# Nine edits at the seams of a two-layer diffusion trunk: PSUM banks, VectorE's order in the joint stage, spread norm parts, a down projection that ends chunk by chunk, and a store in five parts

## The chip, the cores and the metric

The kernel runs on the 8 NeuronCores of one Trainium2 chip. No core waits for another. The metric is the device time of the slowest core in microseconds (us); lower is better. TensorE (PE) multiplies matrices into the eight PSUM banks, VectorE (DVE) and ScalarE (ACT) do the elementwise work, GpSimd (POOL) and SyncE (SP) issue DMA transfers. Each engine runs its own instructions in order and waits on semaphores.

## The reference

Two transformer layers work on two request groups with the same weights: prompts (context tokens, 16 x 256) and samples (latent tokens, 2 x 2048). Cut to what matters here:

```python
def trunk(x, cond, W, ...):
    for l in range(2):
        sh1, sc1, g1, sh2, sc2, g2 = split(silu(cond) @ w_mod[l] + b_mod[l], 6)   # modulation
        h = rmsnorm(x, g_mix_norm[l]) * (1 + sc1) + sh1
        o = even_mixer(h) if l == 0 else odd_mixer(h)     # attention, with output projection
        x = x + g1 * o
        h = rmsnorm(x, g_ffn_norm[l]) * (1 + sc2) + sh2
        gate, val = split(h @ w_up[l], 2)                 # 1024 -> 2 x 2816
        x = x + g2 * ((silu(conv3(gate)) * val) @ w_down[l])
    return rmsnorm(x, g_final)
```

Layer 0 has two attentions side by side (grouped-query and latent), layer 1 a windowed one with a sink logit. Prompts read only themselves; samples read their own keys and cached context keys.

## The kernel before

Each core has two prompts (512 tokens, `xTp`) and 512 sample tokens with 130 more on either side (772, `xTs`, in two chunks of 386 columns; 514 in two of 257 in layer 1). Activations lie transposed: 1024 channels are 8 blocks of 128 partitions, tokens are columns.

Everything is written out by hand: one list of instructions for each engine, with semaphores between them. The PSUM banks are given out by `ring()`, a shared counter modulo 8 (`ring(5)` modulo 5), and `hold(b)`: a tile's matmuls (`room`) wait until the last holder of the same bank has been read. So the place in the ring decides for whom a tile waits.

The stages, in order: prompt projections of layer 0 (`p_tensor`, `p_scalar`, `p_vector`), among them key blocks `hkb`, value tiles `hvb` and the last projections `hn`, `hpq`; the prompts' attention (`pair_attention`, scores in banks 0 to 3, sums in 4 to 7); sums of squares for the samples' first norm (`NW`) and four blocks of modulation (`mods`), then the prompts' output projection (`project_out`); the samples' keys and queries; the samples' attention in layer 0 with 16 units of 20 key tiles (`copy_out` empties the two banks of sums of a unit, and the next unit's first value matmul waits for that); output projection, up and down projection (`ffn_up`, `ffn_down`) for three chunks: prompts, and two of samples; layer 1's input projections; a joint stage; the windowed attention with the prompts' up projection woven in; the prompts' down projection in two parts around the samples' output projection; the samples' up and down projection; the final norm and the store (`final`).

`beside(u, ti)` puts the prompts' second norm of layer 0 (`h2_part`: a multiply and an add per channel block, on DVE) into unit 5 of the samples' attention. DVE has no wait there that ties it to the tiles, so it does them as soon as it has finished the copies of unit 4.

`add_out` serves all output and down projections. Per tile: PE multiplies, DVE adds the gated result into `x` (line 1151), ACT squares it (`square_part`, line 443), PE sums the squares over channels by a matmul with ones (`sum_part`, line 450), `lag` tiles later. After the eighth channel block of a chunk, `norm_rstd` takes Ln and Exp (lines 459 and 461) into `N.rs` and so frees the norm's bank. `norm_apply` then multiplies on DVE (line 484, a ring of three buffers `tm`) and scales and shifts on ACT (line 490). `ffn_down` of layer 0 has 24 tiles: channel block m outside, three chunks inside; weights come in two buffers `wdn`.

The joint stage (`prompt_attention`, called with `q_pe`, `q_act`, `q_dve`) interleaves the prompts' attention of layer 1 with the samples' query projections. In each step t, PE does scores of tile t, a query projection (line 2003), the swap matmul for the rotary turn (line 1240) and the value matmuls of tile t - 2; ACT does the exponentials (line 849), the gain of turn t + 2 (`gain_act`, line 1235, which waits until turn t is complete: `rp_done`) and, in every second step, `pa_fin` (Ln at line 838, Exp at 840); DVE does the turn t + 1 (`s1_turn`: two products, lines 2042 and 2043, and an add, 2049), then in every second step the copies of the unit's two sums (line 867), or the scaling of the last unit (`pa_scale`, lines 876 and 877).

## Time and profile before

| | |
|---|---|
| median of 3 runs | 1356.53 us (1356.48 to 1356.64) |
| the profiled execution | 1357.14 us, span 1356.1 us |
| spans of the eight cores | 1347.0 to 1356.1 us |
| PE, ACT, DVE busy | 1161.6, 779.9, 719.9 us |
| chain that ended last | PE 72%, DVE 10%, issue 7%, ACT 6%, DMA 3% |

A row of the timeline or of the chain begins with its start in us from the span's start and its duration. `xN` counts instructions merged in one row; brackets give the idle time of the engine just before, and what ended it. `ps` is PSUM, `xTs<-ps` is an instruction that writes xTs from PSUM. DMA rows give the issue; the DMA view gives the time to landing.

### The profile page before, as it was taken

Reading aid. Unit: us, or ns where it says so; the run is one execution under the profiler, and the core shown is the slowest. Engines: PE = TensorE matmul, PEld = TensorE weight load, DVE = VectorE, ACT = ScalarE, POOL = GpSimd, SP = SyncE. Lnnn points to the kernel's source line nnn. Section 1 sums busy time; section 2 is a strip of 40 time slices with the busy share of each in tenths; the row PEclk is TensorE's granted clock in tenths of the full one; section 3 lists DMA queues with packets and bytes.
Section 4 is the critical chain, followed back from the end, with each engine's and each line's share of the span. In section 5 each row is a group of like instructions: output and inputs, shape, how many; then the busy total and the mean of one; then the engine's idle time right before and its main releaser. Section 6 shows DMA issues by size and latency. Waiting matters only on the chain.

```text
span 1356.1 us, 24741 instructions; the slowest of 8 cores (1347.0 to 1356.1 us)
## 1 busy us (share of the span) xinstructions
PE 1161.6 (86%) x7414; PEld 654.7 (48%) x7479; DVE 719.9 (53%) x1276; ACT 779.9 (58%) x1310; POOL 118.2 (9%) x187
## 2 busy tenths in 40 slices
PE   2677778689889999899999999988678999898995
PEld 1333344235545555445555555546444554547862
DVE  0368455562463433467666621176666888437742
ACT  2466557659988999564343311177676666334421
POOL 1040000030000000000000000000001121101100
PEclk8787888789999999999999999989898999999998
DMA  9992302245533743254333062650102565808911
GB/s 180 190 193 58 80 16 71 86 96 93 95 64 63 125 78 64 36 102 79 63 63 63 17 116 48 105 109 2 27 18 46 95 94 94 144 1 168 156 21 62
DMA packets 31851, 111.23 MB, mean 82 GB/s; under 512 B 5104, under 2 KB 8592, under 8 KB 30448
## 3 DMA queue, kind: packets, MB, share of 16 engines
q0 software_dynamic: 22752, 86.29, 38.1%
q1 hardware_dynamic: 8976, 23.35, 5.6%
q8 instruction: 71, 1.16, 0.3%
q14 instruction: 52, 0.43, 0.1%
HBM read 188.44 MB, written 5.83 MB: 143 GB/s over the span
## 4 chain that ended last, share of the span: by engine, by line
PE 72%; DVE 10%; issue 7%; ACT 6%; DMA 3%; POOL 0%; DVEq 0%; ACTq 0%; POOLq 0%
PE ps L1762 18%; PE ps L1838 12%; PE ps L927 9%; PE ps L943 9%; PE ps L2158 5%; PE ps L1269 4%; PE ps L1180 3%; DMA wkv<-w_kv 3%; PE ps L621 2%; PE ps L1939 1%; PE ps L450 1%; PE ps L1240 1%; ACT pt L979 1%; DVE ot L1017 1%; PE ps L2003 1%
## 5 line engine op out<-in xcount | busy, mean ns | idle before, releaser
L979 ACT ACTIVATE pt<-ps 128x772 bf16<-128x772 f32 (+7 forms) x480 | 320.2, 754 | 61.5 <-PE ps L943 59.4
L1762 PE MATMUL ps<-h2s,wup 128*128 128x387 bf16 (+3 forms) x1408 | 199.0, 301 | 5.1 <-DMA wup<-w_up_r 2.2
L1762 PEld LDWEIGHTS ps<-h2s,wup 128*128 128x128 bf16 x1408 | 136.8, 97 | 66.4 <-issue 7.2
L1775 ACT ACTIVATE ct<-ps,consts 128x386 f32<-128x386 f32 (+2 forms) x110 | 71.3, 649 | 138.0 <-PE ps L1762 99.8
L1800 DVE SCALAR_TENSOR_TENSOR ct<-ps,consts,ct 128x256 f32<-128x256 f32 (+3 forms) x110 | 64.9, 590 | 72.1 <-ACT ct L1775 72.1
L1838 PE MATMUL ps<-actT,wdn 128*128 128x386 bf16 (+1 forms) x520 | 97.5, 343 | 0.4
L1017 DVE COPY ot<-ps 128x394 f32<-128x394 f32 x32 | 16.7, 563 | 146.6 <-PE ps L927 146.6
L2158 PE MATMUL ps<-h2p,wup 128*128 128x512 bf16 x337 | 88.4, 388 | 5.1 <-DVE ct L2180 3.6
L443 ACT ACTIVATE sqr<-xTs 128x386 bf16<-128x386 f32 (+2 forms) x56 | 28.3, 510 | 111.9 <-DVE xTs L1151 111.9
L1151 DVE SCALAR_TENSOR_TENSOR xTs<-ps,mod,xTs 128x386 f32<-128x386 f32 (+2 forms) x56 | 33.4, 599 | 105.6 <-PE ps L1838 81.3
L927 PE MATMUL ps<-pt,Va 128*128 128x386 bf16 (+1 forms) x320 | 79.9, 332 | 10.2 <-DVE ot L1017 9.1
L927 PE MATMUL ps<-pt,Vb 128*128 128x386 bf16 (+1 forms) x320 | 78.3, 326 | 9.1 <-DVE ot L1017 8.7
L1762 PE MATMUL ps<-h2p,wup 128*128 128x512 bf16 x334 | 77.6, 379 | 1.1 <-issue 0.2
L943 PE MATMUL ps<-QbT,KbT 96*128 96x386 bf16 x320 | 78.1, 325 | 0.3 <-issue 0.2
L1838 PEld LDWEIGHTS ps<-actT,wdn 128*128 128x128 bf16 x528 | 51.2, 97 | 44.4
L450 PE MATMUL ps<-sqr,onesb 128*128 128x512 bf16 (+3 forms) x119 | 42.4, 366 | 35.2 <-ACT sqr L443 33.9
L1803 DVE SCALAR_TENSOR_TENSOR ct<-ps,consts,ct 128x256 f32<-128x256 f32 (+3 forms) x110 | 65.0, 591 | 11.5
L443 ACT ACTIVATE sqr<-xTp 128x512 bf16<-128x512 f32 x40 | 24.2, 625 | 80.4 <-DVE xTp L1151 73.0
L1684 POOL DMA_DIRECT2D wup<-w_up_r x66 | 35.7, 543 | 383.0 <-PE ps L1762 266.3
L1780 ACT ACTIVATE ct<-ct 128x386 f32<-128x386 f32 (+2 forms) x110 | 54.1, 492 | 7.2 <-DVE ct L1803 7.0
L1762 PEld LDWEIGHTS ps<-h2p,wup 128*128 128x128 bf16 x352 | 34.3, 98 | 39.7 <-issue 0.2
L943 PE MATMUL ps<-QaT,KaT 128*128 128x386 bf16 x160 | 52.5, 328 | 0.7 <-ACT Vb L1555 0.4
(267 smaller groups left out, 2014.9 us busy)
## 6 DMA issues: line engine op xcount, KB each, us to landing
wup<-w_up_r POOLq DMA_DIRECT2D x66, 512.0 KB, 6.3
wa<-w_mod POOLq DMA_DIRECT2D x36, 512.0 KB, 5.7
wdn<-w_down_r POOLq DMA_DIRECT2D x8, 704.0 KB, 7.5
wdx<-w_down_r POOLq DMA_DIRECT2D x8, 704.0 KB, 14.1
wm<-w_mod POOLq DMA_DIRECT2D x8, 512.0 KB, 15.5
woute<-w_out_e POOLq DMA_DIRECT2D x2, 2048.0 KB, 24.1
xTs<-xc SPq DMA_DIRECT2D x2, 1544.0 KB, 25.4
wino<-w_in_o POOLq DMA_DIRECT2D x1, 2560.0 KB, 18.9
```

The costliest lines, as they stand in the source:

```text
L450: T.matmul(banks[N.h.b][:, 0:N.n], onesb[:], sqr[g % 4][:, 0:N.n], start=(c == 0), stop=(c == 7)).then_inc(n_mm.sem, n_mm.one())
L927: ins = T.matmul(banks[un["acc"][half].b][:, c0:c1], v_, pt[(un["t0"] + tt) % npt][:nk, half, c0:c1], start=first, stop=last_)
L943: ins = T.matmul(banks[h.b + half][:nk, c0:c1], k_, q_, start=True, stop=True)
L979: A.activation(pt[t % npt][:nk, :, a:b], ps[:nk, h.b:h.b + 2, a:b], AF.Exp, scale=un["scale"]).then_inc(h.empty, 1)
L1269: ins = T.matmul(banks[h.b][0:rows, 0:n], w[:, kc, c0:c0 + rows], hsrc[:, kc, hoff:hoff + n], start=(kc == 0), stop=(kc == 7))
L1762: ins = T.matmul(banks[h.b][:, 0:c1 - c0], wup[q % 4][:, kc, w0:w0 + 128], U["h"][:, kc, c0:c1], start=(kc == 0), stop=(kc == 7))
L1775: A.activation(ct[i % 4][:, 0:v1 - v0], banks[hg.b][:, s_:s_ + v1 - v0], AF.Identity, bias=cb[:, jj:jj + 1], scale=cw[:, jj, 1:2]).then_in ...
L1780: A.activation(ct[(i - 1) % 4][:, 0:v1 - v0], ct[(i - 1) % 4][:, 0:v1 - v0], AF.Silu).then_inc(ff_silu.sem, ff_silu.one())
L1800: V.scalar_tensor_tensor(c_[:, :, lo:n], lg, cw[:, jj, 0:1], c_[:, :, lo:n], ALU.mult, ALU.add).then_inc(own_dve.sem, own_dve.one())
L1803: V.scalar_tensor_tensor(c_[:, :, 0:hi], rg, cw[:, jj, 2:3], c_[:, :, 0:hi], ALU.mult, ALU.add).then_inc(ff_c2.sem, ff_c2.one())
L1838: ins = T.matmul(banks[h.b][:, 0:ch["n"]], w[:, jj, :], ch["act"][:, jj, ch["off"]:ch["off"] + ch["n"]], start=(jj == 0), stop=(jj == NJ - 1))
L2158: ins = T.matmul(banks[h.b], wup[q % 4][:, kc, 128 * what:128 * what + 128], h2p[:, kc, :], start=(kc == 0), stop=(kc == 7))
```

## The change

1. Six turns of the ring are skipped ahead of `hvb`: value tiles move from banks 0 to 3 to banks 6, 7, 0, 1, and the last projections from 4, 5, 6, 7, 0, 1 to 2, 3, 4, 5, 6, 7.
2. Four modulation blocks go into one bank (5) and ahead of the norm sums `NW`, which go to banks 4 and 3; the output projection behind them takes banks 0, 1, 2, 6, 7 and its norm bank 4. DVE gets a wait for the 16 norm sums ahead of a memset.
3. `h2_part` c is done in unit 3 + c of the samples' attention instead of all eight in unit 5.
4. The joint stage's copies of sums go behind the turn's first product (`between`) instead of behind the whole turn.
5. The first down projection goes through blocks 0 to 5 as before, then does 6 and 7 chunk by chunk. The prompts' next norm is applied inside it (`early`), behind tile 20. Weights come in three buffers; the first three loads go behind the load of `band` in POOL's queue.
6. Each `add_out` begins on ACT with a small Ln.
7. The sum of the last square of the prompts' first two down tiles in layer 1 goes behind the first tile of the next projection (`keep`, `carry`).
8. The last output is stored in five parts (2, 2, 2, 1, 1 channel blocks), by SP and ACT in turn, instead of two of 4.
9. `rp0` keeps its place in SBUF longer.

```diff
+        for _ in range(6):
+            ring()
         hvb = [hold(ring()) for t in range(4)]
...
             def pa_vector():
-                for t in range(n + lag + 2):
-                    if t <= n:
-                        fill[2](t)
-                    q = t - lag
+                def pa_copy(q):
                     if 0 <= q < n and tiles[q][1] == 1:
                         u = tiles[q][0]
                         V.wait_ge(hp_pv.sem, base_pv + q + 1)
...
+                for t in range(n + lag + 2):
+                    if t <= n:
+                        fill[2](t, lambda: pa_copy(t - lag))
+                    else:
+                        pa_copy(t - lag)
...
+        hm = hold(5, by=mod_add, at=12, told=False)
+        for k in range(8, 12):
+            mod_pe(k, hm, 4 * (k - 8))
+        V.wait_ge(mod_mm.sem, 12)
+        for k in range(8, 12):
+            mod_dve(k, banks[5][:, 4 * (k - 8):4 * (k - 8) + 4])
...
-            N = Norm(lambda c, a=a, b=b: xTs[:, c, a:b], b - a, bank=ring())
+            N = Norm(lambda c, a=a, b=b: xTs[:, c, a:b], b - a, bank=(4, 3)[ci])
...
-        mods(8, 12)
...
+                    if i == 0:
+                        flush_sums()
                     if i >= lag and due[i - lag][1] is not None:
                         sum_part(due[i - lag][1], due[i - lag][0])
-                for m, N in due[len(work) - lag:]:
-                    if N is not None:
-                        sum_part(N, m)
+                carry.extend(d for d in due[len(work) - lag:] if d[1] is not None)
+                if not keep:
+                    flush_sums()
...
+                    if early is not None and i == early[0]:
+                        V.wait_ge(n_rs.sem, early[1].ready)
+                        for c in range(8):
+                            norm_part_dve(early[1], c)
...
+                A.activation(warm[:, plan["warm"]:plan["warm"] + 1], epsb[:, 0:1], AF.Ln)
...
+                    if early is not None and i == early[0]:
+                        for c in range(8):
+                            norm_part_act(early[1], c, *early[2:])
+                        early[1].mul_done = n_mul.n
...
+        V.wait_ge(w_mm.sem, 16)
         V.memset(Va[:, :, 64:128], 1.0).then_inc(s_ones.sem, s_ones.one())
...
-            if u == 5 and ti % 2 == 1 and ti < 16:
-                h2_part(ti // 2)
+            if 3 <= u < 11 and ti == 14:
+                h2_part(u - 3)
...
-                dwork = [(m, ch, hold(ring(5))) for m in range(8) for ch in chunks]
+                order = [(m, ch) for m in range(6) for ch in chunks] + [(m, ch) for ch in chunks for m in (6, 7)]
+                dwork = [(m, ch, hold(ring(5))) for m, ch in order]
...
-                for m in range(2, 8):
-                    h = dwork[(m - 1) * nc_ - 1][2]
+                for m in range(3, 8):
+                    h = dwork[(m - 2) * nc_ - 1][2]
...
+        ff0 = ffn_down(0, acted, chunks, early=(20, NP1, 1, 0, 0, h1p))
...
-        norm_apply(NP1, 1, 0, 0, h1p)
...
             V.tensor_tensor(w2[:, 0:n], banks[t.hp.b][:, 0:n], tab1[:, 1, o:o + n], ALU.mult).then_inc(t.hp.empty, 1)
+            if between is not None:
+                between()
             V.tensor_tensor(w1[:, 0:n], qgf[t.r % 2][:, 0:n], tab1[:, 0, o:o + n], ALU.mult).then_inc(own_dve.sem, own_dve.one())
...
-        ffn_down(1, None, p_chunk, resident=resident, ms=range(2))
+        ffn_down(1, None, p_chunk, resident=resident, ms=range(2), keep=True)
...
-                if c % 4 == 3:
-                    Y.wait_ge(y_done.sem, y_done.n)
+                if c + 1 in ends:
+                    q = ends.index(c + 1)
+                    a, e = c + 1 - parts[q], (Y, A)[q % 2 if len(parts) > 2 else 0]
+                    e.wait_ge(y_done.sem, y_done.n)
...
-        final(NS3, (o_ys, xTs, OWNOFF))
+        final(NS3, (o_ys, xTs, OWNOFF), (2, 2, 2, 1, 1))
```

## Rows read from the trace of the kernel before

**Rows 1.** The cores: span and mean granted TensorE clock, the slowest.

```profile
core 4: 1356.1 us, clock 0.938
```

**Rows 2.** The chain of waits: start, duration, what; copies of line 1017.

```profile
386.01 1.05 DVE ot L1017 x2
...
403.59 1.04 DVE ot L1017 x2
421.68 1.05 DVE ot L1017 x2
...
545.54 1.05 DVE ot L1017 x2
```

**Rows 3.** The timeline, TensorE's first value matmul behind the late copy.

```profile
404.88 0.81 PE L927 MATMUL ps<-pt,Va 128*128 128x394 bf16 x2 [3.31 <-DVE ot L1017]
```

**Rows 4.** Windows: length, busy us (instructions) per engine, granted clock, DMA share, GB/s.

```profile
404.00:422.00 18.00, 17.01 (x112) 9.09 (x112) 5.96 (x12) 13.54 (x19) 1.06 (x2) 0.81 0.32 60
112.50:116.00 3.50, 1.28 (x9) 0.82 (x8) 3.13 (x6) 2.77 (x5) 0.00 (x0) 0.70 0.00 0
938.80:945.20 6.40, 4.82 (x38) 3.57 (x37) 4.84 (x11) 4.66 (x8) 0.00 (x0) 1.00 0.00 0
```

**Rows 5.** The timeline of the joint stage, one of its loops, DVE and ACT.

```profile
939.31 1.28 DVE L867 COPY ct<-ps 128x512 f32<-128x512 f32 x2
939.49 0.39 ACT L1235 ACTIVATE qg<-ps 128x257 f32<-128x257 f32 x1 [0.66 <-DVE QcS L2049]
...
940.74 1.46 ACT L838 ACTIVATE rp<-ct,esink 64x512 f32<-64x512 f32 x2 [0.86 <-DVE ct L867]
...
944.51 0.43 DVE L2042 TENSOR_TENSOR u<-ps,tab 128x257 f32<-128x257 f32 x1
...
945.38 0.43 DVE L2049 TENSOR_TENSOR QcS<-u,u 128x257 bf16<-128x257 f32 x1
945.72 1.28 DVE L867 COPY ct<-ps 128x512 f32<-128x512 f32 x2
```

**Rows 6.** The timeline from the first down projection's last tile to layer 1's projections.

```profile
879.75 3.76 PE L1838 MATMUL ps<-actT,wdn 128*128 128x386 bf16 x22
881.11 1.28 ACT L459 ACT_TABLE_LOAD   x1
...
887.00 5.74 ACT L490 ACTIVATE h1p<-tm,mod,gm 128x512 bf16<-128x512 f32 x8
...
899.86 10.31 PE L1939 MATMUL ps<-h1p,wino 128*128 128x512 bf16 x47
```

**Rows 7.** The timeline from the prompts' key blocks to their attention's start.

```profile
77.78 2.52 DVE L740 CAST Kbp<-ps 64x512 bf16<-64x512 f32 x4
...
79.23 4.04 PE L673 MATMUL ps<-cqp,wuq 128*128 128x512 bf16 x18
...
89.31 3.92 ACT L979 ACTIVATE pt<-ps 128x1024 bf16<-128x1024 f32 x4 [3.61 <-PE ps L943]
```

**Rows 8.** The timeline, start of the prompts' output projection in layer 0.

```profile
126.35 7.42 PE L1180 MATMUL ps<-OTp,woute 128*128 128x512 bf16 x23 [3.06 <-DVE mod L382]
```

**Rows 9.** The timeline of TensorE's sums around layer 1's output projection.

```profile
1165.29 0.38 PE L450 MATMUL ps<-sqr,onesb 128*128 128x512 bf16 x1 [1.57 <-ACT sqr L443]
...
1178.35 0.27 PE L450 MATMUL ps<-sqr,onesb 128*128 128x257 bf16 x1 [0.99 <-ACT sqr L443]
```

**Rows 10.** DMA issues: count, KB each, median us from issue to landing.

```profile
wdn<-w_down_r POOLq DMA_DIRECT2D x8, 704.0 KB, 7.5
...
y_s<-xTs SPq DMA_DIRECT2D x2, 1024.0 KB, 4.8
...
n_ck<-ct SPq DMA_DIRECT2D x1, 256.0 KB, 3.3
```

**Rows 11.** The timeline at the end: table load and final norm.

```profile
1342.99 1.28 ACT L459 ACT_TABLE_LOAD   x1 [0.66 <-PE ps L450]
...
1345.80 5.39 DVE L2322 SCALAR_TENSOR_TENSOR xTs<-xTs,consts,rs 128x512 f32<-128x512 f32 x8 [4.24 <-ACT rs L461]
```

More of the change, by code:

```diff
@@ L414, in build_program @@
         rst = [mem.alloc("rst%d" % i, [512], F32) for i in range(3)]
-        plan = dict(part=0, norm=0, sq=0, rs=0, rp=0)
+        plan = dict(warm=0, part=0, norm=0, sq=0, rs=0, rp=0)
         rs_users = {}
@@ L1124, in build_program, with flush_sums, add_out @@
         mem.free("sqw")
-        mods(8, 12)
         mem.free("Qap", "Qbp", "Kap", "Vap", "Kbp", "Vbp")
-        def add_out(work, mm, l, k, lag=2, after=None):
+        carry = []
+        def flush_sums():
+            for m, N in carry:
+                sum_part(N, m)
+            carry.clear()
+        def add_out(work, mm, l, k, lag=2, early=None, keep=False):
             for m, ch, h in work:
@@ L1152, in ao_vector @@
                                            ).then_inc(h.empty, 1)
-                    if after is not None and i == after[0]:
-                        after[1]()
+                    if early is not None and i == early[0]:
+                        V.wait_ge(n_rs.sem, early[1].ready)
+                        for c in range(8):
+                            norm_part_dve(early[1], c)
             def ao_scalar():
                 done = None
-                for m, ch, h in work:
+                A.activation(warm[:, plan["warm"]:plan["warm"] + 1], epsb[:, 0:1], AF.Ln)
+                plan["warm"] += 1
+                for i, (m, ch, h) in enumerate(work):
                     if ch["norm"] is not None:
@@ L1181, in mm @@
                 ins.then_inc(h.full, 1)
-            work = [(m, ch, hold(ring(5))) for ch in chunks for m in range(8)]
+            work = [(m, ch, hold(on[ring(5)])) for ch in chunks for m in range(8)]
             add_out(work, mm, l, 0)
@@ L1676, in build_program @@
         wup = [mem.alloc("wup%d" % i, [8, 256], BF16) for i in range(4)]
-        wdn = [mem.alloc("wdn%d" % i, [NJ, 128], BF16) for i in range(2)]
+        wdn = [mem.alloc("wdn%d" % i, [NJ, 128], BF16) for i in range(3)]
         vmask = mem.alloc("vmask", [2, HALO], F32, top=True)
@@ L1694, in build_program @@
             up_load(q)
-        for q in range(2):
-            dn_load(q)
         def window(c0, cs, l, k, norms=True, bank0=6):
@@ L1718, in build_program @@
         G.dma_start(out=band[:], in_=d_band).then_inc(ld_band.sem, ld_band.dma())
+        for q in range(3):
+            dn_load(q)
         def ffn_up(l, units, first, actT, q0, resident=()):
@@ L2035, in s1_values_act, with s1_turn @@
                     ins.then_inc(h.empty, 1)
-        def s1_turn(i):
+        def s1_turn(i, between=None):
             c0, o, n, out = tiles[i]
@@ L2085, in build_program @@
         rp = mem.alloc("rp0", [TP], F32)
-        prompt_attention(units, (pp, ct[2:4], [rp], ["pp%d" % i for i in range(4)] + ["rp0"]), (q_pe, q_act, q_dve))
+        prompt_attention(units, (pp, ct[2:4], [rp], ["pp%d" % i for i in range(4)]), (q_pe, q_act, q_dve))
         A.wait_ge(st_new.sem, st_new.n)
@@ L2284, in build_program @@
         NP2.mul_done = n_mul.n
-        mem.free("QcS", "KcS", "VcS", "KcX", "VcX", "band", "th0", "th1", "OTp1", "h2p1")
+        mem.free("rp0", "QcS", "KcS", "VcS", "KcX", "VcX", "band", "th0", "th1", "OTp1", "h2p1")
         h2s = mem.alloc("h2s1", [8, TQ1], BF16)
```

39 lines of the change are left out of this document (21 added, 18 removed).

## The prediction

> **What bounds the kernel now.** I read the cores first: the slowest spans 1356.1 us [rows 1]; its profiled execution took 1357.14 us, 0.6 us above the median of 1356.53. All sums below go by that execution. The chain of waits comes next. It runs almost all the way through TensorE, and leaves it only at seams: where one stage's result has to pass VectorE and ScalarE before TensorE can go on. Every edit aims at such a seam, so I read each in the timeline, with the granted clock by windows, since an idle TensorE also comes back at the low level.
>
> **Layer 0's norm parts (`beside`).** Copies of the attention sums (line 1017) start a unit. They come at 386.01, 403.59 and 421.68, and from there to 545.54 eight times at 15.48 us each [rows 2]. The two units in between took 35.67 us, so 35.67 - 2 x 15.48 = 4.7 us are extra. In the first, sixteen VectorE steps of `h2_part` sit ahead of the copy, and TensorE waits 3.31 us for it [rows 3]. In the next, the clock's mean is 0.81 over 18 us: 18 x 0.19 / 0.5 = 6.8 us at 1.2 GHz [rows 4]. The change puts one part (two steps) into each of eight units. VectorE reaches it right after the unit's copies, with most of the 15.5 us still ahead, so it is hidden. I take -4.7; bounds -4.0 and -4.7.
>
> **Layer 1's joint stage (`pa_copy` inside `s1_turn`).** The present loop of 6.41 us, from copy to copy [rows 5]: copies at 939.31 (1.28 long, to 940.59), ScalarE's Ln at 940.74, then Exp and the two scalings, the turn's first product at 944.51, its last add at 945.38, copies again at 945.72. The change lets the copies start behind the first product, at about 944.85: 0.87 us earlier. TensorE waits on those copies, so at first sight the loop shrinks by 0.87. But look at the gain (line 1235) at 939.49: it waited 0.66 us for the add of that same turn, and stands ahead of Ln in ScalarE's queue. It may only go when the turn is complete (`rp_done`), and now the copies lie before that completion. New order: copies start 0.34 after the first product, take 1.28; second product and add end 0.88 later (the add ends at 945.81, 0.96 behind the start of the second product at about 944.85, which overlaps the copy by 0.08); gain 0.09 later; Ln 0.35 after that. From Ln to Ln: 3.77 (940.74 to 944.51) + 0.34 + 1.28 + 0.88 + 0.09 + 0.35 = 6.71, against 6.41. So +0.30 a unit. Six of eight units have such a gain (`t < 16`). The first starts +0.45, five steps add 1.5, and the seventh, with no gain in front, gives back 0.87: +1.1 us in all. Bounds: -6 (0.87 x 7, if Ln doesn't stand behind the gain) and +3.
>
> **First down projection's tail (order, `early`, Ln warmed).** Now the last block of a 386-column chunk starts at 879.75 and takes 3.76 us; with its norm matmul I count 3.81. It ends at 883.5. ScalarE loads a table at 881.11 (1.28 us), begins the prompt's norm parts only at 887.00 and needs 5.74 for eight; TensorE is through the prompts' projections at 899.86 + 10.31 = 910.17 [rows 6]. In the new order the prompt chunk ends four blocks earlier, at 883.5 - 15.2 = 868.3. VectorE takes block 20's result at 872.3, then waits for the prompt's rstd (Ln and Exp of 512 columns, estimated at 0.7 each by the products' 5.39 / 8 [rows 11]) and multiplies; ScalarE's parts run from about 876.1 to 881.9. Behind this wait are queued: on VectorE the adds of blocks 21 and 22, on ScalarE their squares. TensorE must have block 21's square before the last block: it is idle from 879.9 to 882.5. So 2.6 us are given back. The last block ends at 886.4, its add, square and sum take 1.5, and the projections' first bank is bank 7, which the last chunk's Ln frees: start at 889.0. From there 72 matmuls by 0.219 (10.31 / 47) and 1.9 for the values: 906.7. That is -3.5 if the clock holds. It has fallen after less: over 112.5:116, busy 1.28 of 3.5 us, the mean is 0.70 [rows 4]. One low stretch of 3.4 us costs 1.7. I take one: -1.8; bounds -3.5 and 0. Loads: three `wdn` buffers instead of two, the first three moved on Pool's queue behind `band`. A load lands 7.5 us after issue [rows 10]; these are wanted only after the whole up projection, which hides them, and the matrices 6 and 7, used alternately, are fetched two matrices ahead. Nothing, or 7.5 us once without that cover. The fifth `wup` load now stands behind these three, but is issued only when nine blocks of the up projection are done: nothing.
>
> **Prompts' last projections (six turns of the ring).** Attention's first scores wait for a bank that VectorE frees last; ScalarE stood idle 3.61 us before 89.31, so it was free at 85.7 [rows 7]. With the ring moved, scores need banks freed early. But the value projections now sit in the banks of key blocks 2 and 3. VectorE empties these from 77.78 on, four in 2.52 us: the third at 79.7, where TensorE now starts them, in place of 77.0. Eight matmuls at 0.224 (4.04 / 18) and the eighteen of 4.04 us end at 85.5, not 83.3. ScalarE's last copies end 2.3 later than now, at 88.0, and the first exponential comes at 88.1: -1.2. Bounds: -2.2 (TensorE is warm then, and the first unit runs faster) and 0 (it goes cold in the new wait).
>
> **Modulation and wide norms after that attention.** The output projection waited 3.06 us for VectorE's modulation adds [rows 8]; in banks 6, 7, 0, 1, 2 it can start when attention's last output is there, some 1.2 us earlier. But the modulation now waits for bank 5, the norm sums follow it, and the first output's add stands behind eight norm products on VectorE either way. I take 0, bounds -0.4 and +1.3. The new wait of VectorE (16 norm sums) has the same cover, and the same upper bound.
>
> **Deferred sum, warmed Ln in layer 1.** TensorE waited 1.57 us for the second prompt square, and 0.99 behind a table load [rows 9]. The sum goes behind the output projection's first block, the load into ScalarE's idle time before it: -2.6, bounds -2.6 and -2.0. Seven small activations at 0.2 us (an estimate from nothing shorter than the 0.35 above) lie in ScalarE's idle time.
>
> **End.** A 1.28 us table load stands on the path at 1342.99 [rows 11]: -1.3. There is no further time between it and Ln in this chain. The Trainium skill, "ScalarE: Activation LUTs", What ACT_TABLE_LOAD costs, counts a drain of about 1.38 us with each switch; by it each of the three loads would be worth 2.66, some 4 us more in all. Stores: VectorE's eight products end at 1345.80 + 5.39 = 1351.2, and the last megabyte lands 4.8 later [rows 10, 11]. A 256 KB store lands in 3.3. I take the last one, with others still under way, at 3.1 to 3.8: -1.5; bounds -0.5 and -1.8. The Trainium skill, "DMA: Bandwidth & Descriptors", Issuing engines are not separate DMA queues, speaks against a gain from ScalarE's queue as such; I count only size. `rp0` freed later costs no instruction.
>
> **Sum:** -4.7 + 1.1 - 1.8 - 1.2 + 0 - 2.6 - 1.3 - 1.5 = -12.0; 1357.1 - 12.0 = 1345.1, less the 0.6 to the median: 1344.5 us. Loads at the stages' starts hang on the work before them, so earlier steps shift whole.
>
> **Rivals.** (1) The joint stage gains what the order promises: -6 in place of +1.1, so 1337.4. For: VectorE's copies are what TensorE waits on. Against: ScalarE's order. (2) The seams' gains go back to the clock: the new waits in the down projection and in the prompts' value projections each cost a stretch at 1.2 GHz, tail 0 and first attention 0: 1344.5 + 1.8 + 1.2 = 1347.5, and with the joint stage at +3 1349.4. For: rows 4. (3) Slower: the joint stage goes cold. TensorE is busy 4.82 of 6.40 us there, at full clock [rows 4]. At 1.2 GHz it needs 9.6 a unit, and is then the bound: (9.6 - 6.7) x 6 = 17.6, so 1362. [...] (4) The spread parts aren't hidden: eight units are each late by a bit, together by the same 4.7 us, which gives 1344.5 + 4.7 = 1349.2. Against: each has a unit of 15.5 us to itself.
>
> **Chances.** Forecast 0.62, (1) 0.13, (2) 0.15, (3) 0.04, (4) 0.06. The forecast's own bounds give about 1339 to 1348; with (1) and (2) the range is 1337.0 to 1350.0. 0.2% is 2.7 us, about what a measurement of this kernel can tell from no change; below 1353.8 counts as faster: 0.93, within 0.03, slower 0.04.
>
> **What would show it.** Right: sixteen copies of line 1017 evenly 15.5 apart and no low clock there; in the joint stage the gain behind the add behind the copies, loop 6.7; TensorE idle once, some 2.6 us, before the last down block; no table load late in a stage; span's end about 3.5 us behind the last product. Wrong: a loop of 5.6 in the joint stage, low clock in it, or a seam where TensorE waits as long as before with another releaser.

## The result, and the profile after

The changed kernel takes 1346.76 us (median of 4 runs, 1345.95 to 1349.78) against 1356.51 for the kernel before on the same chip: ratio 0.9933, 95% interval 0.9916 to 0.9949, which is 9.1 us less. The forecast was 1344.5, in a range of 1337.0 to 1350.0. The sign and the range held; the gain came out a quarter smaller than the 12.0 us forecast. In some executions of every version the cores of one die, or of both, are some per cent slower at a lower granted clock; the ratios are taken without them.

The slowest core of eight sets the time, and which one that is changes from run to run. So the table takes the profiled executions apart by stages, from the start of one line's first (or last) instruction to that of another's, and gives the mean over the eight cores, in us. "Final scaling" of the samples means the last of its eight products.

| stretch | before | after | difference | forecast |
|---|---|---|---|---|
| query latents scaled, to first exponential of the first attention | 13.6 | 14.2 | +0.6 | -1.2 |
| on to the first output projection | 36.6 | 35.7 | -0.9 | 0 |
| on to the first latent projection | 19.3 | 21.7 | +2.4 | 0 (bound +1.3) |
| samples' attention, first copy to last | 237.1 | 232.0 | -5.0 | -4.7 |
| first down projection to layer 1's first sample projection | 126.1 | 123.7 | -2.4 | -1.8 |
| layer 1's joint stage, first projection to the windowed attention | 69.1 | 70.5 | +1.4 | +1.1 |
| layer 1's last up projection of the prompts to their final scaling | 66.3 | 64.5 | -1.8 | -2.6 |
| samples' last up projection to their final scaling | 49.4 | 48.1 | -1.3 | -1.3 |
| final scaling to the end | 5.7 | 4.8 | -0.9 | -1.5 |
| everything else | | | -1.1 | 0 |
| whole span | 1351.0 | 1341.9 | -9.1 | -12.0 |

The cores of the profiled execution (1345.95 us; before 1357.14), fastest and slowest, answer to [rows 1]:

```profile
core 1: 1339.7 us, clock 0.957
core 2: 1344.9 us, clock 0.945
```

**Spread norm parts.** The chain of waits, copies of the attention sums (core 2), against [rows 2]:

```profile
387.70 1.05 DVE ot L1023 x2
403.05 1.05 DVE ot L1023 x2
...
542.17 1.05 DVE ot L1023 x2
```

From the second copy to that at 542.17 every unit is 15.3 to 15.6 us long, the last one 14.9; the pair of units that took 35.67 us is gone. A window on the same stretch (length, busy us and instructions of TensorE matmul, weight load, VectorE, ScalarE, GpSimd, then granted clock, DMA share, GB/s) has the clock at 1.00 where [rows 4] had 0.81:

```profile
404.00:422.00 18.00, 16.53 (x136) 9.54 (x137) 9.54 (x19) 16.19 (x23) 1.06 (x2) 1.00 0.35 61
```

**Joint stage.** The timeline of one loop (core 2: start, duration, instruction, idle time before it and what ended it), against [rows 5]:

```profile
924.83 1.05 PE L2032 MATMUL ps<-h1s,wino 128*128 128x257 bf16 x8 [1.05 <-ACT qg L1263]
925.09 0.43 DVE L2071 TENSOR_TENSOR u<-ps,tab 128x257 f32<-128x257 f32 x1
925.43 1.28 DVE L867 COPY ct<-ps 128x512 f32<-128x512 f32 x2
...
927.15 0.43 DVE L2080 TENSOR_TENSOR QcS<-u,u 128x257 bf16<-128x257 f32 x1
...
927.67 0.39 ACT L1263 ACTIVATE qg<-ps 128x257 f32<-128x257 f32 x1 [2.07 <-DVE QcS L2080]
...
928.08 1.46 ACT L841 ACTIVATE rp<-ct,esink 64x512 f32<-64x512 f32 x2
...
931.85 0.43 DVE L2071 TENSOR_TENSOR u<-ps,tab 128x257 f32<-128x257 f32 x1
932.20 1.28 DVE L867 COPY ct<-ps 128x512 f32<-128x512 f32 x2
```

The copies start 0.34 us behind the turn's first product, as forecast, and the loop is 932.20 - 925.43 = 6.77 us (forecast 6.71, before 6.41). The gain waits 2.07 us for the add that the copies have pushed back, and Ln stands behind it. From Ln to Ln the terms come out one by one: the first is 0.5 us later than before (forecast 0.45), the next five steps are 0.35 us longer each (forecast 0.30), and the seventh, with no gain in front, gives back 0.87.

**First attention.** The timeline of core 4, against [rows 7, 8]:

```profile
78.26 3.57 PE L667 MATMUL ps<-wukv,ckvp 128*128 128x512 bf16 x8 [2.25 <-DVE Kbp L743]
...
81.62 4.10 PE L676 MATMUL ps<-cqp,wuq 128*128 128x512 bf16 x18
...
123.82 5.34 PE L1208 MATMUL ps<-OTp,woute 128*128 128x512 bf16 x24
...
126.12 4.37 DVE L485 TENSOR_TENSOR tm<-xTs,rs 128x386 f32<-128x386 f32 x8
...
130.40 2.06 DVE L1171 SCALAR_TENSOR_TENSOR xTp<-ps,mod,xTp 128x512 f32<-128x512 f32 x3
...
132.38 0.38 PE L451 MATMUL ps<-sqr,onesb 128*128 128x512 bf16 x1 [3.22 <-ACT sqr L444]
132.59 3.29 PE L1208 MATMUL ps<-OTp,woute 128*128 128x512 bf16 x8
```

Windows of the same core and columns as above:

```profile
129.20:132.40 3.20, 0.02 (x1) 0.05 (x1) 3.12 (x6) 3.20 (x8) 0.00 (x0) 1.00 0.98 243
132.40:136.10 3.70, 3.70 (x10) 1.36 (x11) 0.17 (x2) 0.87 (x2) 0.00 (x0) 0.57 0.37 144
```

TensorE waits 2.25 us ahead of the value tiles and then takes 3.57 us for eight matmuls, 0.45 each, twice the 0.224 of the forecast; over 78.26:81.60 the granted clock is 0.50. The output projection no longer waits at its start. It runs three tiles at full speed, stops for 3.22 us, and the fourth tile behind the stop takes 3.29 us at a granted clock of 0.57.

**Tail of the first down projection.** The timeline of core 2, against [rows 6]:

```profile
870.12 5.22 DVE L485 TENSOR_TENSOR tm<-xTp,rs 128x512 f32<-128x512 f32 x8 [2.14 <-ACT rs L462]
...
870.90 5.75 ACT L491 ACTIVATE h1p<-tm,mod,gm 128x512 bf16<-128x512 f32 x8 [0.96 <-DVE tm L485]
...
875.25 1.14 DVE L1171 SCALAR_TENSOR_TENSOR xTs<-ps,mod,xTs 128x386 f32<-128x386 f32 x2
876.56 0.92 ACT L444 ACTIVATE sqr<-xTs 128x386 bf16<-128x386 f32 x2
...
877.21 0.32 PE L451 MATMUL ps<-sqr,onesb 128*128 128x386 bf16 x1 [2.40 <-ACT sqr L444]
```

TensorE stands 2.40 us ahead of the last block (forecast 2.6), for the sum of a square. Its add stands on VectorE behind the eight products and is done by 875.9; the square starts at 876.56, when ScalarE is through its own eight parts (870.90 and 5.75 long). So both queues hold it up, ScalarE's last.

**End.** The timeline of core 2 and its DMA issues (KB each, us to landing), against [rows 10, 11]:

```profile
1333.51 0.69 ACT L460 ACTIVATE rs<-ps,epsb 128x512 f32<-128x512 f32 x1 [0.67 <-PE ps L451]
...
1335.02 5.39 DVE L2354 SCALAR_TENSOR_TENSOR xTs<-xTs,consts,rs 128x512 f32<-128x512 f32 x8 [2.96 <-ACT rs L462]
```
```profile
y_s<-xTs ACTq DMA_DIRECT2D x1, 256.0 KB, 4.3
```

No table load stands ahead of Ln. On this core the last 256 KB land in 4.3 us; on the eight cores it is 3.4 to 5.0, 3.9 in the mean, where the forecast had 3.1 to 3.8.

### The profile page after: what moved, and what is told of

The parts are those of the page before. It is cut to its first block, busy times and chain, and to the rows that moved or that the text cites. A ratio compares the mean times of both kernels' runs of the same rounds, so it can differ in the third digit from the quotient of the medians.

```text
span 1344.9 us, 24821 instructions; the slowest of 8 cores (1339.7 to 1344.9 us)
## 1 busy us (share of the span) xinstructions
PE 1162.3 (86%) x7479; PEld 652.9 (49%) x7479; DVE 720.4 (54%) x1276; ACT 780.0 (58%) x1317; POOL 118.2 (9%) x187
## 4 chain that ended last, share of the span: by engine, by line
PE 72%; DVE 11%; issue 7%; ACT 6%; DMA 3%; DVEq 0%; POOL 0%; ACTq 0%; POOLq 0%
PE ps L1791 18%; PE ps L1868 12%; PE ps L933 10%; PE ps L949 10%; PE ps L2189 5%; PE ps L1297 4%; PE ps L1208 3%; DMA w<-w_mod 2%; PE ps L624 2%; PE ps L451 2%; PE ps L1968 1%; ACT pt L985 1%; DVE ot L1023 1%; PE ps L1268 1%; ACT rp L841 1%
## 5 line engine op out<-in xcount | busy, mean ns | idle before, releaser
L1829 DVE SCALAR_TENSOR_TENSOR ct<-ps,consts,ct 128x256 f32<-128x256 f32 (+3 forms) x110 | 64.9, 590 | 69.6 <-ACT ct L1804 69.5
L2189 PE MATMUL ps<-h2p,wup 128*128 128x512 bf16 x352 | 91.3, 388 | 3.9 <-DVE ct L2211 3.4
L1791 PE MATMUL ps<-h2p,wup 128*128 128x512 bf16 x352 | 79.1, 379 | 0.0
L1713 POOL DMA_DIRECT2D wup<-w_up_r x66 | 35.7, 542 | 377.6 <-PE ps L1791 261.1
L1791 PEld LDWEIGHTS ps<-h2p,wup 128*128 128x128 bf16 x352 | 34.4, 98 | 39.6 <-issue 0.2
L1171 DVE SCALAR_TENSOR_TENSOR xTp<-ps,mod,xTp 128x512 f32<-128x512 f32 x24 | 17.7, 749 | 65.5 <-PE ps L1868 56.9
```

The lines of the kernel that those rows point to most:

```text
L1791: ins = T.matmul(banks[h.b][:, 0:c1 - c0], wup[q % 4][:, kc, w0:w0 + 128], U["h"][:, kc, c0:c1], start=(kc == 0), stop=(kc == 7))
L1829: V.scalar_tensor_tensor(c_[:, :, lo:n], lg, cw[:, jj, 0:1], c_[:, :, lo:n], ALU.mult, ALU.add).then_inc(own_dve.sem, own_dve.one())
L2189: ins = T.matmul(banks[h.b], wup[q % 4][:, kc, 128 * what:128 * what + 128], h2p[:, kc, :], start=(kc == 0), stop=(kc == 7))
```

## The experiments

Diffs are against the changed kernel. The times of stretches are means over the cores of one execution unless said otherwise. Where a ratio to the kernel before is given, but for the last kernel's, its 95% interval overlaps that of the changed kernel (0.9916 to 0.9949), so the argument rests on the stretches. The order of edit 2 and its banks were not run apart, nor the small logarithm alone, and edit 9 was not undone.

### The two bank parts

```diff
-        for _ in range(6):
-            ring()
         hvb = [hold(ring()) for t in range(4)]
...
             hpq.append(hold(ring()))
+        for _ in range(6):
+            ring()
```

> The changed kernel with one part undone: the six skipped ring turns stand behind the prompts' last projections, not ahead of their value tiles, so that these eleven tiles have the banks of the kernel before and everything behind them has the banks of the changed one. My theory: the turns moved TensorE's wait and did not remove it (2.25 us for DVE's key copy ahead of the first value tile in the changed trace). From the first scaling of the query latents to the first exponential of the first attention: 13.6 us as before the change (changed kernel 14.0, medians over the cores). Time about 0.4 us under the changed kernel, 1346.3. Rival, the forecast's own reason (the turns save 1.2 us): the stage comes to 14.8 or more and the time to 1348. Third: the stage is the same either way and the first attention's clock decides, then the stretch from the first exponential to the first output projection moves by over 1 us.

Measured: 13.6 us to the first exponential, on all eight cores (changed 13.8 to 15.3, mean 14.2). So the skipped turns cost 0.6 us on average, and up to 1.6 on a core. The mean span does not show it (1342.8 us, changed 1341.9): stretches behind that this edit does not touch move by more. The timeline of core 4 shows why they save nothing:

```profile
76.02 2.20 PE L667 MATMUL ps<-wukv,ckvp 128*128 128x512 bf16 x8
...
78.24 4.04 PE L676 MATMUL ps<-cqp,wuq 128*128 128x512 bf16 x18
...
87.61 1.04 PE L949 MATMUL ps<-Qap,Kap 64*128 64x256 bf16 x8 [5.33 <-DVE Qbp L751]
88.32 3.92 ACT L985 ACTIVATE pt<-ps 128x1024 bf16<-128x1024 f32 x4 [3.61 <-PE ps L949]
```

The old banks let the value tiles follow at once, 2.20 us instead of 3.57, and pay with 5.33 us at the scores. The new banks pay 2.25 us earlier and 1.4 us in slow matmuls, and ScalarE's and VectorE's copies of the queries come later by both.

The other part: the four modulation blocks go back behind the wide norms and into banks 4 to 7.

```diff
-        hm = hold(5, by=mod_add, at=12, told=False)
-        for k in range(8, 12):
-            mod_pe(k, hm, 4 * (k - 8))
...
-            N = Norm(lambda c, a=a, b=b: xTs[:, c, a:b], b - a, bank=(4, 3)[ci])
+            N = Norm(lambda c, a=a, b=b: xTs[:, c, a:b], b - a, bank=(2, 3)[ci])
...
+        hs = [hold(4 + k, by=mod_add, at=9 + k, told=False) for k in range(4)]
+        for k in range(4):
+            mod_pe(8 + k, hs[k])
...
-        V.wait_ge(w_mm.sem, 16)
...
-        NF = Norm(lambda c: xTp[:, c, :], TP, bank=4, own=rsp)
+        NF = Norm(lambda c: xTp[:, c, :], TP, bank=5, own=rsp)
...
-                                           n=TP, cond=0, norm=NF)], 0, on=(0, 1, 2, 6, 7))
+                                           n=TP, cond=0, norm=NF)], 0)
```

> The changed kernel with another part undone: the two wide norm sums stand ahead of layer 0's last four modulation blocks again, in banks 2 and 3, the blocks in banks 4 to 7, the first output projection turns on banks 0 to 4 and its norm sum is in bank 5; the wait for the sixteen sums ahead of DVE's fill is gone. The skipped ring turns stay as changed. My theory: this part cost 1.9 us net: first exponential to first output projection 36.6 us again (changed 35.6), first output projection to first latent projection 19.2 us (changed 22.1), because the projection's first squares wait no longer behind the eight products of the first wide norm, and TensorE's 3.2 us wait ahead of the fourth block with the fall of its clock to 0.50 goes. Time 1344.8. Rival (the later stretch is a matter of the clock's phase, not of the order): the sum of the two stretches stays at 57.7 and the time at 1346.8.

Measured: 36.6 us to the output projection and 19.9 on to the latent projection (medians), 56.5 together, between the 55.8 expected and the rival's 57.7. But the stretch ahead of them was 15.1, at the upper end of what the skipped turns give, so that the three together are 71.6 in the median, 69.0 to 74.3 on single cores, against 71.7. Its ratio to the kernel before, 1.001 (0.9959 to 1.0062), can't be used: in the profiled execution six of the eight cores span 1356 to 1364 us, the other two 1338 and 1344, and the loss lies in stages far from the edit (20 us in the last FFN on two cores, 18 us in the samples' attention on two others). Its three shortest executions, 1347.5 to 1349.0 us, are not below the changed kernel's 1346.8, where 1344.8 was expected. Alone, this run decides nothing.

> The changed kernel with both parts undone (the ring turns and the order and banks of modulation, wide norms and first output projection). My theory: the two costs add, 0.4 and 1.9 us: from the first scaling of the query latents to the first latent projection 69.4 us as before the change (changed 71.7), time 1344.5. Rival (each works only in company of the other, by the banks they share through the ring): undone together they give less than the better of the two undone alone.

Both edits together. Measured: 69.6 us from the scaling to the latent projection, 69.6 to 69.8 on all cores (changed 71.6, before 69.5), ratio 0.9919 (0.9899 to 0.9938). The two parts together cost 2.0 us here, and undoing both gives all of it back; the mean span is 2.6 us shorter (1339.3). The timeline of core 4:

```profile
123.91 7.32 PE L1207 MATMUL ps<-OTp,woute 128*128 128x512 bf16 x24 [2.68 <-ACT rs L460]
...
125.09 4.37 DVE L485 TENSOR_TENSOR tm<-xTs,rs 128x386 f32<-128x386 f32 x8
...
131.35 0.38 PE L451 MATMUL ps<-sqr,onesb 128*128 128x512 bf16 x1
131.57 1.89 PE L1207 MATMUL ps<-OTp,woute 128*128 128x512 bf16 x8
```

The same eight products stand ahead of the first residual add. But here TensorE waits 2.68 us before the projection, spends its slow matmuls (7.32 us for 24) while VectorE is busy with those products anyway, and comes to the fourth tile at full clock: 1.89 us, not 3.29.

```diff
-        norm_apply(NW[0], 0, 0, 1, hfw[:, :, 0:386])
...
                                            n=TP, cond=0, norm=NF)], 0, on=(0, 1, 2, 6, 7))
+        norm_apply(NW[0], 0, 0, 1, hfw[:, :, 0:386])
```

> The changed kernel with the first wide norm's eight products (4.37 us of DVE) moved from ahead of the first output projection's residual sums to behind them. My theory: TensorE's 3.22 us ahead of the projection's fourth tile, with the fall of the clock to 0.50, come from these products; without them ahead the wait is under 1 us and from the first output projection to the first latent projection it is 17 to 19.5 us (changed 22.1). Some of it comes back behind, since the latent projections now wait for the products one by one: from the first scaling of the query latents to the first copy of the samples' attention 247.5 to 249.5 us (mean of the cores; changed 250.1). Rival (the products are needed first in any case and the loss is in the banks): 21 us and more, and no less than 250.

Measured: output projection to latent projection 19.5 us (changed 21.7), and the fourth tile 1.89 us long:

```profile
129.58 0.38 PE L451 MATMUL ps<-sqr,onesb 128*128 128x512 bf16 x1
129.80 1.89 PE L1208 MATMUL ps<-OTp,woute 128*128 128x512 bf16 x8
```

So the products ahead of the adds are what stops TensorE. But more comes back behind than I had expected: 252.8 us from the first scaling to the samples' first copy, against 250.1, where I had expected 247.5 to 249.5. The latent projections wait 2.25 us for the first product, then pace themselves by ScalarE's parts. Here, products ahead of the adds are the better order; what costs is where the slow matmuls lie.

### The joint stage

```diff
                     if t <= n:
-                        fill[2](t, lambda: pa_copy(t - lag))
-                    else:
-                        pa_copy(t - lag)
+                        fill[2](t, None)
+                    pa_copy(t - lag)
```

> The changed kernel with DVE's order in layer 1's joint stage undone: the copies of the prompts' sums stand behind the whole of a turn again. My theory: the copy between a turn's product and sum delays the turn, ScalarE's gain waits for that turn and stands ahead of the logarithm, so the new order costs: copies 6.41 us apart on average again (changed 6.77 at most), first joint copy to last 44.3 us (changed 46.5), first sample tile to first joint copy 16.8 (changed 16.0), together 1.4 us less, time 1345.4. Rival (the order is right and something else in the stage got slower, the clock for one): first copy to last stays at 46 to 47 or grows, up to the 6 us that the new order was to save, 1347 to 1353.

Measured: 44.3 us first copy to last (changed 46.5), 16.8 before it (changed 16.0), the whole stage 69.1 against 70.5: the new order costs 1.4 us. Ratio 0.9913 (0.9889 to 0.9937).

```diff
-            if t.r >= 2:
-                A.wait_ge(rp_done.sem, t.r - 1)
+            if t.r >= len(qgf):
+                A.wait_ge(rp_done.sem, t.r - len(qgf) + 1)
...
-            A.activation(qgf[t.r % 2][:, 0:n], banks[t.h.b][:, 0:n], AF.Copy, scale=gain).then_inc(t.h.empty, 1)
+            A.activation(qgf[t.r % len(qgf)][:, 0:n], banks[t.h.b][:, 0:n], AF.Copy, scale=gain).then_inc(t.h.empty, 1)
...
-        qgf = [mem.alloc("qg1%d" % i, [385], F32) for i in range(2)]
+        qgf = [mem.alloc("qg1%d" % i, [385], F32) for i in range(3)]
```

> The changed kernel with a third buffer for the gained tile of layer 1's joint stage, so that ScalarE's gain waits for the turn before the one it waited for. My theory: the new order of DVE loses because the gain waits for the sum of the turn that the copy has delayed (2.07 us, changed trace) and stands ahead of the logarithm; with a third buffer both stalls of TensorE go (1.05 us ahead of the projection, 0.37 ahead of the values) and the copies stand 5.2 to 6.0 us apart on average, first joint copy to last 37 to 42 us (changed 46.5, the old order 44.3). Rival (the loop is bound by the logarithm, exponential and scaling chain between the copy and the release of its tile, so that the gain's wait is only slack): still 6.7 us apart, 46 to 47 us.

Measured: 39.5 us, 7.0 less than the changed kernel, on every core (39.5 to 39.6). The timeline of core 0:

```profile
922.22 1.28 DVE L867 COPY ct<-ps 128x512 f32<-128x512 f32 x2
...
922.82 0.39 ACT L1263 ACTIVATE qg<-ps 128x257 f32<-128x257 f32 x1 [0.43 <-PE ps L2032]
...
923.64 1.46 ACT L841 ACTIVATE rp<-ct,esink 64x512 f32<-64x512 f32 x2 [0.44 <-DVE ct L867]
...
927.76 1.28 DVE L867 COPY ct<-ps 128x512 f32<-128x512 f32 x2
```

The gain now waits for TensorE's projection alone and is done before the copies end; Ln follows them 0.14 us later. The loop is 5.54 us. That is the forecast's own first look: 6.41 less the 0.87 by which the copies come earlier.

> The changed kernel with the third buffer for the gained tile of layer 1's joint stage, and DVE's old order (the copies behind the whole of a turn). It is the fourth corner of a square: two buffers and old order 44.3 us from first joint copy to last, two and new order 46.5, three and new order 39.5. My theory: the new order is sound in itself (with two buffers and the old order TensorE waits 9.0 us for the copies, in 7 waits) and was spoilt by the gain's wait alone, so that three buffers with the old order come between, 41 to 44 us. Rival (the buffer does all of it and the order is worth nothing or less): 38.5 to 40 us.

Both of the last two edits. Measured: 44.3 us, as with two buffers. The timeline of core 0:

```profile
919.17 1.28 DVE L867 COPY ct<-ps 128x512 f32<-128x512 f32 x2
...
925.26 0.39 ACT L1262 ACTIVATE qg<-ps 128x257 f32<-128x257 f32 x1 [0.16 <-PE ps L2031]
925.53 1.28 DVE L867 COPY ct<-ps 128x512 f32<-128x512 f32 x2
```

The gain is early here too, and the loop is still 6.36 us, then 6.41 in the next five. It runs copies, Ln, Exp, scalings, a whole turn, copies, all but Ln and Exp on VectorE, and the buffer touches none of it. I had expected 41 to 44. The square has no additive part: the order alone +2.2, the buffer alone 0, both -4.8.

### Norm products

```diff
-            if 3 <= u < 11 and ti == 14:
-                h2_part(u - 3)
+            if u == 5 and ti % 2 == 1 and ti < 16:
+                h2_part(ti // 2)
```

> The changed kernel with the norm parts of the samples' attention undone: all eight beside unit 5. The forecast has 4.7 us for it: first copy of the attention to last 237.1 us again (changed 232.0), and the unit with the parts is 23.9 us long against 15.4 to 15.6 of its neighbours. Rival (a part of the 5.1 us measured is the clock or the stage around it, not this edit): 233 to 236 us.

Measured: 237.0 us on the median core (before 237.1, changed 232.05). The 4.7 us of the forecast are 4.9 there, and 4.4 in the mean (236.4), since two cores take only 234.9: over 401:419, the unit behind the late copy, core 5 keeps a granted clock of 1.00, where core 2 has 0.81.

```diff
-                order = [(m, ch) for m in range(6) for ch in chunks] + [(m, ch) for ch in chunks for m in (6, 7)]
+                order = [(m, ch) for m in range(8) for ch in chunks]
...
-        ff0 = ffn_down(0, acted, chunks, early=(20, NP1, 1, 0, 0, h1p))
+        ff0 = ffn_down(0, acted, chunks)
...
+        norm_apply(NP1, 1, 0, 0, h1p)
```

> The changed kernel with the first down projection's tail undone: blocks in the old order, no norm products inside it, the prompts' norm products behind it. What remains there is the warmed logarithm. My theory: the two new things saved 3.5 us between the first down projection's first block and the samples' first layer 1 projection: 104.2 and 21.9 us again (changed 105.5 and 17.2), 126.1 less up to 1.0 for the logarithm's table, which the warmed one takes off; time 2.5 to 3.5 us over the changed kernel. Rival (the forecast's bound): this edit is worth 1.8 us or less, and the rest of the gain in this stretch is the table, then the sum is 124.5 or less.

Measured: 104.2 and 21.8, together 126.0 us on seven cores, as before the change (126.1). So all of the gain here is the order and the early products, and neither the warmed logarithm nor the third weight buffer, which this kernel keeps, gives anything in this stretch. Core by core, the changed kernel takes 122.6 us on two cores and 123.9 to 124.3 on six: a gain of 3.5 or of 1.8 to 2.2. The expected 3.5 holds where the clock does. The windows of three cores of the changed kernel show it. Core 0 (124.3) falls behind the wait, in the down projection's last block:

```profile
876.00:880.00 4.00, 3.87 (x14) 1.88 (x15) 0.00 (x0) 1.44 (x3) 0.00 (x0) 0.62 0.02 4
```

Core 2 (123.9) has 1.00 there and falls later, in the prompts' projection of layer 1:

```profile
884.00:888.00 4.00, 3.84 (x12) 1.56 (x13) 2.71 (x5) 4.00 (x8) 0.84 (x2) 0.62 0.99 157
```

Core 1 (122.6) falls in neither place:

```profile
876.00:880.00 4.00, 3.02 (x18) 1.74 (x19) 0.11 (x1) 2.32 (x5) 0.00 (x0) 1.00 0.02 4
...
884.00:888.00 4.00, 4.00 (x19) 1.85 (x19) 2.81 (x6) 4.00 (x8) 0.71 (x2) 1.00 1.33 236
```

```diff
-        early=(20, NP1, 1, 0, 0, h1p)
+        early=({20: [0, 1, 2], 21: [3, 4, 5], 22: [6, 7]}, NP1, 1, 0, 0, h1p)
```

> The changed kernel with the eight early norm products of the first down projection's tail cut in three: three behind the residual sum of tile 20, three behind that of 21, two behind that of 22. My theory: TensorE's 2.40 us ahead of the last block come from the two residual sums that stand behind all eight products (5.22 us of DVE); cut in three they go, and from the first down projection's first block to layer 1's first projection it is 103.0 to 103.7 us (changed 105.5, or 107.1 on the cores where the clock falls in between). Rival: the two projections of layer 1 want the same norm products either way, and what TensorE gains ahead of its last block it waits for at the first prompt projection (1.08 us now): the stretch keeps 105 us and more.

Measured: 102.7 us on all eight cores from the first down projection to the first prompt projection (changed 105.4 or 107.1), 3.4 less on average. The timeline of core 2: the last block follows the sum, and neither waits.

```profile
867.61 1.89 DVE L485 TENSOR_TENSOR tm<-xTp,rs 128x512 f32<-128x512 f32 x3
...
869.81 0.32 PE L451 MATMUL ps<-sqr,onesb 128*128 128x386 bf16 x1
869.97 3.76 PE L1868 MATMUL ps<-actT,wdn 128*128 128x386 bf16 x22
```

Ahead of the first prompt projection TensorE waits about 1 us for its bank with and without this edit (0.99 and 1.08 us), so nothing is paid back there. 0.4 us come back ahead of the first joint copy.

### Deferred sum and store

```diff
-        ffn_down(1, None, p_chunk, resident=resident, ms=range(2), keep=True)
+        ffn_down(1, None, p_chunk, resident=resident, ms=range(2))
...
-        final(NS3, (o_ys, xTs, OWNOFF), (2, 2, 2, 1, 1))
+        final(NS3, (o_ys, xTs, OWNOFF))
```

> The changed kernel with the store of the last output in two parts of 1 MB instead of five, and the first two sums of the last FFN's prompts not deferred behind the next projection's first block. The forecast has 1.5 us for the store and 1.57 for the deferred sum: from the last scaling to the end 5.6 to 5.8 us again (changed 4.6, so 1.2 more), and from the second layer's last up projection of the prompts to its output projection's end (first start to last) 1.3 to 1.6 us more than the changed kernel's 27.6. Rival for the sum (the changed trace has 0.69 us of waiting left at the deferred sum, so most of the gain is the warmed logarithm's table): 0.3 to 0.9 us more.

Measured: 28.6 us against 27.6 for the sum, so deferring is worth 1.0, between the rival's 0.3 to 0.9 and the expected 1.3 to 1.6. That leaves, by subtraction, 1.2 of the 2.2 us between 29.8 and 27.6 for the warmed logarithm (0.99 in [rows 9]). TensorE waits 1.58 us again, as in [rows 9]:

```profile
1160.27 0.38 PE L451 MATMUL ps<-sqr,onesb 128*128 128x512 bf16 x1 [1.58 <-ACT sqr L444]
```

From the final scaling to the end: 5.7 us (5.6 to 5.8 on single cores) against 4.8 in the mean of the changed kernel (4.6 in the median). The five parts are worth 0.9 by the means of these two executions. Over all the versions with five parts, changed kernel and experiments, the mean is 4.6, so 1.1. The parts are both smaller and issued by two engines in turn; no run separates the two.

### All amendments together

> The changed kernel with four amendments: the two bank parts undone (ring turns; modulation, wide norms and first output projection), the third buffer for the gained tile of the joint stage with DVE's new order, and the early norm products of the first down projection's tail cut in three. My theory: the gains measured one by one add, since they lie in stages apart: means of the cores 250.1 to 247.5 us from the first scaling of the query latents to the samples' first copy (2.6), 345.5 to 342.0 from the last copy to the first layer 1 projection (3.5), 46.5 to 39.5 in the joint stage (7.0): 13.1 us under the changed kernel's 1346.8, so 1333.7, less by up to 1.5 us if the windowed attention behind takes its longer time (173.7 against 172.1). Ratio to the kernel before 0.982 to 0.986. Rival (the stages trade their gains through the granted clock, which falls to 0.5 to 0.8 in stretches of each): less than 9 us, over 1337.5.

Measured: 1337.93 us (median of 5, 1335.43 to 1338.28), ratio 0.9856 (0.9842 to 0.9869). Against the changed kernel's 1346.76 that is 8.8 us, which is the rival's side of its bounds (less than 9, over 1337.5). The two kernels were measured at different times; against the kernel before, run beside each, the difference of the two ratios is 10.4 us, and that of the mean spans is 10.7 (1341.9 to 1331.2). Either way it is less than the 13.1 expected. The first attention gave its 2.5 us and the joint stage its 7.0. The stretch from the last attention copy to layer 1's projections gave 1.4 of 3.5: all cores take 29.9 to 30.0 us ahead of the first up projection, where five of the changed kernel take 28.3, and seven take 18.8 behind the prompts' first projection, where six with the cut products alone took 17.1. The second can be seen in windows behind the down projection's end, core 0 here and core 2 of the kernel with the cut products alone below:

```profile
876.00:880.00 4.00, 2.66 (x7) 1.14 (x9) 2.13 (x5) 3.30 (x6) 2.23 (x4) 0.73 0.87 196
880.00:884.00 4.00, 4.00 (x17) 1.73 (x16) 3.73 (x8) 4.00 (x8) 0.00 (x0) 0.85 1.42 215
```

```profile
876.00:880.00 4.00, 3.42 (x16) 1.66 (x17) 2.23 (x4) 3.91 (x8) 1.37 (x3) 1.00 1.13 233
```

The clock falls on the one and holds on the other (1.00 in its next 4 us too): (0.27 + 0.15) x 4 = 1.7 us of full-speed work lost. So the rival has a part of the truth: stages do trade gains through the clock. The cores of this execution span 1327.3 to 1337.2 us.

## Why the prediction was right, and where it was wrong

**Spread norm parts: right.** 4.7 forecast, 5.0 in the trace, 4.4 in the mean and 4.9 in the median by the run that undoes them.

**Joint stage: right, with its reason.** The forecast set +1.1 against a rival of -6, on one observation: the gain waits for its turn's sum and stands ahead of Ln. It was +1.4, and each term of the sum came out within 0.1 us. Taking that wait away turned the stage from +1.4 to -5.5 (69.1 before, 63.6), close to the rival's 6: both the price of the order and the price of the wait were in [rows 5].

**Prompts' last projections: wrong in sign.** Forecast -1.2, measured +0.6. The step that failed is "eight matmuls at 0.224". TensorE got its bank about when the forecast said, and the wait was 2.25 us, but behind it the eight took 3.57 us, 1.8 more than 8 x 0.224, and that is the whole miss. The forecast had this as the zero of its bounds ("it goes cold in the new wait"); the measured +0.6 lies outside them.

**Modulation and wide norms: wrong.** Forecast 0, bounds -0.4 to +1.3; measured +1.4 (-0.9 and +2.4). The step that failed is "the first output's add stands behind eight norm products on VectorE either way". That is true, and the order of instructions is the same. What changed is TensorE: its low clock lay under those products before (granted clock 0.69 over its first 24 matmuls), and lies behind them now (0.57 at the fourth tile), on the path. Of rival (2), which had the first attention at 0, this half came true and more: the first attention as a whole was forecast at -1.2 and measured at +2.1. That miss of 3.3 us is more than the whole gap between -12.0 and -9.1; the other stretches made up the rest, so the total lies nearer the forecast than the parts do, and that is luck.

**Tail of the down projection: right at both ends.** -1.8 was forecast, with one stretch of low clock that costs 1.7 us, and -3.5 as the bound without one. Six cores gained 1.8 to 2.2, two 3.5. The idle time was 2.40 us where 2.6 were forecast. The forecast took an idle TensorE to come back at the low level; on cores 1, 2, 3, 5 and 6 it came back from these 2.40 us at 1.00, and on three of these the clock fell later.

**Deferred sum and logarithm: mis-sized.** -2.6 forecast, -1.8 measured. The sum is worth 1.0 and not 1.57, since 0.69 us of waiting remain behind the output projection's first block:

```profile
1159.67 0.38 PE L451 MATMUL ps<-sqr,onesb 128*128 128x512 bf16 x1 [0.69 <-ACT sqr L444]
```

The step that failed took the block as long enough to cover an add and a square. With the 1.2 left for the logarithm the two make 2.2 us; 0.4 of them is lost again on the way to the final scaling, which no run explains.

**End.** The table load was right (1.3 forecast, 1.3 measured). The Trainium skill, "ScalarE: Activation LUTs", What ACT_TABLE_LOAD costs, counts a drain of 1.38 us more with each switch; the trace does not agree, as the stretch with nothing else changed lost 1.3 us. The store was worth 0.9 to 1.1 and not 1.5: its last part lands in 3.9 us in the mean, not in 3.1 to 3.8, and in up to 5.0 on a core.

**Everything else** (-1.1) holds stretches for which the forecast had nothing: the windowed attention (-1.4), the way to the first up projection (-0.9), where edit 6 adds a small logarithm but takes no table load away, the samples' up projection (-0.5), +1.4 ahead of the samples' attention, and 0.3 ahead of the first attention. In the first two and the fourth the changed kernel's cores differ among themselves by 1.7 to 3.0 us. The way to the first up projection can be read: a core takes either 28.3 or 30.0 us (before 29.7 to 29.9 on all). Core 2 (28.3) has a granted clock of 1.00 over 557:587; core 0 (30.0) has 0.74 and 0.92 in the two windows of 5 us from 560.5, which is (0.26 + 0.08) x 5 = 1.7 us of full-speed work lost. Nor is it an even draw: 41 of the 64 cores of the kernels that have both bank parts and the spread norm parts take the shorter time, one of sixteen with both bank parts undone, none of eight with the norm parts together. So edits far ahead seem to have a say in it, and a part of what undoing the bank parts gives is lost again there (30.0 on all cores of the last kernel). What in them decides is left open, and so are the other stretches.

## What to carry to other kernels

Before moving work ahead on one engine, follow each semaphore the moved-past work signals: an instruction of another engine may wait for it and head that engine's queue. Here one more buffer of 1.5 KB a partition turned a loss of 1.4 us into a gain of 5.5, and neither edit was worth anything without the other. A wait of TensorE can cost its length and slow matmuls behind it, so ask what covers those: a wait at the start of a stage that another engine bounds anyway can be free, and the same wait three tiles later is not. Work slipped into a busy stage goes in pieces no longer than the slack of what stands behind it.

## What the runs showed of the hardware that I had not expected

TensorE's eight value matmuls took 3.57 us behind a wait of 2.25 us and 2.20 us without one, on the same engine with the same operands. The low clock costs in steps, and not on every core: from the first down projection to the prompts' projection the cores of one execution take 105.4 to 105.5 or 107.1 us and nothing between, and the way to the first up projection 28.3 or 30.0. The landing of a small store varies: the last of five parts, 256 KB, took 3.4 to 5.0 us on the eight cores of one execution and 3.3 to 4.1 in the last kernel, where a 256 KB store by itself took 3.3 [rows 10] and the last of two of 1 MB 4.7 to 4.9 on all cores. So a fourfold smaller store lands 0.9 us sooner in the mean.
